# The skip term of a state-space step is added to the intra-chunk product, next to the chained chunk states

## The diff under test

The skip term is no longer added to the product with the chained state but to the intra-chunk product. The operation stands right behind the chaining of the chunk states, waits there for a new signal from the intra-chunk matmuls, and itself signals y_read. What is left behind y_full is the multiplication by the decay and one addition.

```diff
@@ semaphores
+        yi_full = sem("intra_products_ready")
@@ VectorE, ssd_step
                 ins.then_inc(p_done, 1)
+                dve.wait_ge(yi_full, kt + 1)
+                dve.scalar_tensor_tensor(t_a[:, 0, :], xs[:, q, :], pcol(L, G_D + t), kb[0][:, 0:T], ALU.mult, ALU.add).then_inc(y_read, 1)
+                dve.drain()
                 if j == TILES_PER_GROUP - 1 and not last:
                     group_b(g_next)
...
                 dve.wait_ge(y_full, kt + 1)
                 dve.tensor_tensor(yi, yi, eab[:, q, :], ALU.mult)
                 dve.drain()
-                dve.scalar_tensor_tensor(t_a[:, 0, :], xs[:, q, :], pcol(L, G_D + t), yi, ALU.mult, ALU.add)
-                dve.drain()
-                dve.tensor_tensor(t_a[:, 1, :], kb[0][:, 0:T], t_a[:, 0, :], ALU.add).then_inc(y_read, 1)
+                dve.tensor_tensor(t_a[:, 1, :], yi, t_a[:, 0, :], ALU.add)
                 dve.drain()
@@ TensorE, ssd_step
-                        pe.matmul(kb[0][ch, c0:c0 + n], xdt[0:n, c, ch], rhs, start=True, stop=True)
+                        ins = pe.matmul(kb[0][ch, c0:c0 + n], xdt[0:n, c, ch], rhs, start=True, stop=True)
+                ins.then_inc(yi_full, 1)
```

## The computation

```python
lmat = jnp.exp(jnp.where(causal, seg, -jnp.inf))
cb = jnp.einsum('bcign,bcjgn->bcijg', cc, bc)
y_intra = jnp.einsum('bcijgr,bcjgrp->bcigrp', cb[..., None] * lmat, xdt)
...
final, prev = lax.scan(step, init.reshape(b, g, r, p, n), ...)
y_inter = jnp.einsum('bcign,bcgrpn->bcigrp', cc, prev) * jnp.exp(acum)[..., None]
y = (y_intra + y_inter).reshape(b, nc * chunk, h, p)[:, front:front + t]
...
y = y + prm['d_skip'][l].astype(f32)[:, None] * xs
y = rmsnorm(y * jax.nn.silu(z), prm['ssd_norm'][l])
```

## Baseline

| what | value |
|---|---|
| median of 3 runs | 2165.03 us |
| lowest and highest of them | 2163.43 and 2165.84 us |
| the profiled execution | 2164.07 us |
| its span, first to last instruction | 2162.3 us |
| mean granted TensorE clock | 0.97 of full |
| TensorE, VectorE, ScalarE, GpSimd busy | 2008.5, 966.3, 925.6, 1246.0 us |
| state-space loops, about | 347 to 590 us and 1413 to 1660 us of the span |

### Profiler output for the unedited kernel

How to read it: one execution, slowest core, us unless ns; L and a number is a source line. 1 busy time by engine, 2 the same in 40 slices (tenths; PEclk the granted TensorE clock), 3 DMA queues, 4 the chain that set the end, 5 groups by cost and what they waited for, 6 DMA issues and landing times.

```text
span 2162.3 us, 39577 instructions
## 1 busy us (share of the span) xinstructions
PE 2008.5 (93%) x13486; PEld 1972.4 (91%) x13486; DVE 966.3 (45%) x2021; ACT 925.6 (43%) x1354; POOL 1246.0 (58%) x555
## 2 busy tenths in 40 slices
PE   6999978999999997999999998789998999899997
PEld 6999977889899997999889998788888999889997
DVE  3221177777645425221152212777776363352212
ACT  4343355555333434333343333455554234443332
POOL 5667743444366565666666666434444666666675
PEclk9999998999899999999999999999999999999998
DMA  4444422444344443444434444234344444434442
GB/s 162 145 142 155 156 80 91 153 141 151 125 153 145 145 138 97 141 141 155 146 99 144 151 154 138 80 102 152 131 152 143 134 147 136 138 101 141 145 156 103
DMA packets 86328, 292.28 MB, mean 135 GB/s; under 512 B 15728, under 2 KB 15728, under 8 KB 86256
## 3 DMA queue, kind: packets, MB, share of 16 engines
q1 hardware_dynamic: 68544, 249.13, 35.8%
q10 hardware_dynamic: 17712, 42.22, 5.6%
HBM read 269.29 MB, written 22.02 MB: 135 GB/s over the span
## 4 chain that ended last, share of the span: by engine, by line
PE 84%; DVE 9%; DVEq 2%; issue 2%; DMA 1%; ACT 1%; POOL 1%; ACTq 0%; SPq 0%
PE gb L1021 25%; PE gb L1025 23%; PE gb L1024 23%; PE kb L1157 1%; PE gb L1073 1%; DVE gb L747 1%; PE gb L1076 1%; PE gb L1077 1%; DVEq L701 1%; PE kb L1143 1%; PE kb L1135 1%; DVE t_a L696 1%; DVE t_a L815 1%; PE kb L1118 1%; PE kb L1164 1%
## 5 line engine op out<-in xcount | busy, mean ns | idle before, releaser
L354 POOL TENSOR_TENSOR wlo<-wraw,whi 128x1024 fp32r<-128x1024 f32 x474 | 1139.5, 2404 | 829.7 <-ACT whi L429 811.9
L1021 PE MATMUL gb<-ahi,whi 128*128 128x336 f32 x2256 | 745.6, 331 | 21.3 <-ACT bc L496 6.3
L1025 PE MATMUL gb<-ahi,wlo 128*128 128x336 f32 x2256 | 721.7, 320 | 0.0
L1024 PE MATMUL gb<-alo,whi 128*128 128x336 f32 x2256 | 720.6, 319 | 0.0
L429 ACT ACTIVATE whi<-wraw 128x1024 fp32r<-128x1024 f32 x474 | 494.7, 1052 | 183.7 <-PE gb L1021 122.6
L1021 PEld LDWEIGHTS gb<-ahi,whi 128*128 128x128 f32 x2256 | 431.3, 191 | 27.8 <-POOL wlo L354 11.0
L1024 PEld LDWEIGHTS gb<-alo,whi 128*128 128x128 f32 x2256 | 431.6, 191 | 0.0
L1025 PEld LDWEIGHTS gb<-ahi,wlo 128*128 128x128 f32 x2256 | 429.4, 190 | 0.0
L1021 PE MATMUL gb<-bhi,whi 128*128 128x336 f32 x1248 | 395.6, 317 | 4.4 <-DVE blo L975 4.4
L1024 PE MATMUL gb<-blo,whi 128*128 128x336 f32 x1248 | 393.6, 315 | 0.0
L1025 PE MATMUL gb<-bhi,wlo 128*128 128x336 f32 x1248 | 393.2, 315 | 0.0
(11 more groups left out here) (169 smaller groups left out, 2080.6 us busy)
## 6 DMA issues: line engine op xcount, KB each, us to landing
wraw<-wts SPq DMA_DIRECT2D x474, 512.0 KB, 3.7
ssm_o<-tail ACTq DMA_DIRECT2D x32, 576.0 KB, 4.0
st<-ssm_in ACTq DMA_DIRECT2D x32, 512.0 KB, 4.6
x<-x_in ACTq DMA_DIRECT2D x2, 672.0 KB, 5.0
y<-x ACTq DMA_DIRECT2D x2, 672.0 KB, 3.2
pool_o<-tail ACTq DMA_DIRECT2D x2, 540.0 KB, 5.3
tail<-pst_in ACTq DMA_DIRECT2D x2, 480.0 KB, 4.3
conv_o<-cso ACTq DMA_DIRECT2D x48, 13.5 KB, 2.0
```

Source lines behind the costliest of these rows:

```text
L354: pool.tensor_tensor(wlo[:, s, :], wraw[:, s, :], whi[:, s, :].bitcast(F32), ALU.subtract).then_inc(w_lo, 1)
L1021: ins = pe.matmul(gb[bank][:, 0:T], whi[:, slot, w], xh, start=first and j == 0, stop=False)
L1024: pe.matmul(gb[bank][:, 0:T], whi[:, slot, w], xl, start=False, stop=False)
L1025: ins = pe.matmul(gb[bank][:, 0:T], wlo[:, slot, w], xh, start=False, stop=last and j == tiles - 1)
```

## Forecast, written ahead of the run

TensorE, busy 93% of the span, was taken as the bound, with transposes waiting for VectorE. From 2165.03 us, 30.7 for waits and 6.5 for clock falls came off: 2127.8, forecast 2128 us, range 2118 to 2144.

## Timing with the edit

The kernel now needs 1.7% less time.

The change took the kernel from 2164.23 us (4 runs, 2160.13 to 2165.84) to 2127.55 us (4 runs, 2122.17 to 2128.70): a ratio of 0.9833, interval 0.9818 to 0.9847. The forecast was 2128.0 us, range 2118 to 2144. The profiled execution of the changed kernel took 2128.70 us, its span is 2126.9 us; that is 35.4 us less than the span before.

The account below looks back on a forecast made before the run.

Parts of the forecast that it names:

- Step 1: On VectorE: the moved skip operation, priced 0.8 us, signals y_read near 404.7, before TensorE asks at 407.8; its new wait costs nothing.
- Step 2: On TensorE at the transposes L1118: their wait for VectorE goes, gaining 1.05 us per step, ends 0.98 and 1.15.
- Step 3: At the cs matmuls L1135, which need so_done (L828), late next: margin 1.26 us, no new wait.
- Step 4: On VectorE: the moved operation makes L809 some 0.55 us late, four times per layer; TensorE stays the bound.
- Step 5: At each layer's last hand-over, two in all, L1135 waits for L828 directly: only VectorE's shortening counts, 0.64 us each.
- Step 6: TensorE's clock in layer two's loop: the four falls behind L1118's waits go with them, 6.5 us given back.
- The clock at the layers' ends: Low clock at a layer's last step, 20.5 and 6.8 us: taken as 0, with 6.9 us up or down for the range.
- A2: TensorE's waits go but the clock falls in the loop stay: 2134.3 us; chance 0.25.
- B: The wait moves to L1135, so a step gains only what VectorE's path gains: 2143.3 us; chance 0.12.
- C: Nothing happens, because something else holds the transposes L1118: 2165 us; chance 0.04.
- D: The string of small matmuls L1164, L1173, L1118 makes the clock falls, one in every step: slower, 2176 us; chance 0.04.

## Review

### Why the prediction was right

**Step 1** (y_read comes early, the new wait costs nothing) held: L801 has no idle time before it in 32 executions, and the transposes' wait went whole. The operation was priced at 0.8 us and takes 0.56, with no address time to be seen in front of it. What the step said of the cover was right in direction: without it VectorE stands for 1.6 to 1.9 us a step, and with the copy no longer held that costs 0.35 a step, not the whole wait, because VectorE had slack: in layer two's loop of the changed kernel it waits 17.0 us for TensorE.

**Step 2** (1.05 us per step) held for the hand-over itself and was a little low on average: 1.14, inside the ends of 0.98 and 1.15. From the products with the chained states to the transposes it took 2.76 us before (406.01 to 408.77) and takes 1.71 now (387.24 to 388.95): 1.05. The transposes follow the sample updates exactly as priced, 0.07 us before their modelled end (387.86 + 1.16 = 389.02, start 388.95). What was missed stands behind them, but only in a group's last step, where the hardware loop turns; the step of the earlier trace rows is one, the second below is not:

```profile
409.47 0.41 PE L1021 MATMUL gb<-ahi,whi 128*128 128x336 f32 x1 [0.15 <-issue]
...
438.85 0.54 PE L1118 MATMUL kb<-con,t_b 128*128 128x128 f32 x3 [0.98 <-DVE t_a L817]
439.17 0.41 PE L1021 MATMUL gb<-ahi,whi 128*128 128x336 f32 x1
```

At the turn the x unit's first matmul started 0.70 us behind the transposes' start (408.77 to 409.47), in the ordinary step 0.32 (438.85 to 439.17); now it is 0.30 or 0.31 in all of these steps (388.95 to 389.26). There are four such turns, 0.69 to 0.75 us each, so some 1.6 us of the 2.5 by which 28 x 1.14 exceeds 28 x 1.05. Why the turn took longer behind a wait no run shows.

**Step 3** (so_done is late next, margin 1.26 us, no new wait) held: 1.17 us in the step shown. But the margin isn't free up to its end: in the run with one more addition 0.6 us on the path cost 0.31 a step, and three additions used up the margin and VectorE's slack together.

**Step 4** (L809 late only in a group's first step, VectorE not the bound) held: in those steps z's product, L813 now, shows no wait (at 415.44 and 470.62 us), and four steps with one of them among them took 55.25 us (401.06 to 456.31) where they took 59.82 (406.07 to 465.89).

**Step 5** (the last hand-over) held for the wait: 2.5 us against 2.7. Two waits of it remain, and with the low clock behind them they were dearer than the step knew: the run with another order took 17 us off.

**Step 6** (the falls go) held: 5.9 us against 6.5. Waits of about 1 us once a step (the kernel before twice, the signal at the gate product) came with 3 to 6 falls in some 28 steps, the waits of 0.5 to 1.6 us in front of L1167 with the copies held with 6, waits of 0.25 us and none at all with no fall. But a wait isn't enough: in layer two of the run with three additions 13 waits of 0.5 to 1.5 us in front of L1140 brought none. In the kernel before, four of the seven falls of both executions stand behind a group's last step, where 0.4 us more followed the wait. The rule of the Trainium skill, "TensorE: Matmul & The Clock Gate", section "A second HAM failure mode: psum-queue depth-cycling", that short idle spells between groups of matmuls can make the clock swing, agrees with the runs that had falls; by it the forecast was 37.2 us, and the loops gave 37.87. Which waits bring a fall, it doesn't say, and no run here shows it.

**The clock at the layers' ends** was kept at 0, with 6.9 us either way. It came out on the losing side: layer two joined layer one at 20.5 us. So did the kernel before in its second execution, both layers at 20.5; the 6.8 us of the earlier trace rows were the rare case. The loss of 2.4 us there and the wait's extra 0.09 us a step (28 x 0.09 = 2.5) cancelled. That the total came out within 0.5 us of the forecast, closer than its terms, is luck.

**The rivals.** A2 (falls stay) fell with the loops' clock. B (the wait moves to L1135) is real, but not at the changed kernel's margin: 0.6 us of slip took back 0.31 a step, and 1.75 the whole gain. C fell with the waits. D (the string of small matmuls makes the falls) fell: the string L1167, L1176, L1120 runs without a pause in every step of the changed kernel, and no clock falls in a loop.

### What to carry to other kernels

When a buffer's reader stands at the end of a dependent chain only because a sum was written in that order, reorder the sum so that the reader runs where its engine has slack, and then check two things: that the new wait is behind work that is always later, and how large the margin of the next wait is. Price a stall of the matrix engine with what the clock does behind it, not by its length: here a wait of 1 us cost 1.6 more when it brought a fall, and two of 2.5 us cost 17 with the low clock behind them, which was not of the same length in every run. Read a run by the stretch that the edit touches, not by its total alone: one run here looked free because it lost 9.7 us in the loops and won as much elsewhere.

### What the runs showed that was not expected

A VectorE copy of 24 columns between two on-chip memory tiles, 0.18 us alone, is held while GpSimd works on two tiles: in the changed kernel it took up to 2.14 us, and the eight held ones ended within 0.04 us of GpSimd's operation. The Trainium skill, "GPSIMD Engine Reference", section "1. Specifications", lists that GpSimd shares its interfaces to the on-chip memory SBUF with VectorE, in contention with VectorE instructions in a two-port mode or with two inputs in SBUF; "VectorE: DVE Perf Modes", section "Mode 2×_2P — use both read ports for one tensor", describes a mode in which a copy uses both read ports, and which is closed to a source in PSUM. The rows agree: with one source in PSUM, 48 operations took 0.185 us on average and none was held. Those two sections give no size for it; here it was 34 us between the two runs with the skip operation ahead of the conv (falls of the clock in the slower one included) and 9 us between the two with the last step in another order.

A stall of 2.5 us at a layer's end was followed by 20.5 us at 1.2 GHz although TensorE was busy for 19.6 of them; in the reordered step, whose longest wait for the chained states is 0.9 us, the low stretches are 3.4 and 6.8 us long. But stalls of the same 2.5 us were followed by 3.4 and 13.7 us in one run, and stalls of 4.6 and 4.2 us, with three additions, by 13.7 and 6.8. What sets the length stays open.
